# A two-layer hybrid backbone: the first half of the second one-hots made behind the top-k, in pairs, and stored three chunks later

### What does this kernel compute?

```python
def peer(h, w_q, subkeys, u, v):       # D_MODEL 1024, 8 heads, 128 x 128 = 16384 experts, top 16
    hb = h.reshape(n_tok // PEER_BLOCK, PEER_BLOCK, D_MODEL)
    def block(xb):                     # 128 tokens
        q = (xb @ w_q).reshape(PEER_BLOCK, PEER_HEADS, 2, PEER_QDIM // 2)
        s = jnp.einsum('thpd,hpkd->thpk', q, subkeys).astype(jnp.float32)
        s1, i1 = lax.top_k(s[:, :, 0], PEER_TOPK)
        s2, i2 = lax.top_k(s[:, :, 1], PEER_TOPK)
        cand = (s1[..., :, None] + s2[..., None, :]).reshape(...)
        cidx = (i1[..., :, None] * PEER_KEYS + i2[..., None, :]).reshape(...)
        sc, pos = lax.top_k(cand, PEER_TOPK)
        idx = jnp.take_along_axis(cidx, pos, axis=-1)
        g = jax.nn.softmax(sc, axis=-1).astype(xb.dtype)
        act = jax.nn.gelu(jnp.einsum('thkd,td->thk', u[idx], xb))
        return jnp.einsum('thk,thkd->td', g * act, v[idx])
```

### What was edited?

The 16 groups of the first 128 tokens were made at chunks 60, 62, ..., 90, and are now made two at a time at chunks 99 to 106; those of the last 128 tokens stay at chunks 107 to 122. Every store was issued five chunks behind its making, and is now issued three behind it. So the first 16 stores move from chunks 65, 67, ..., 95 to 102 to 109, two per chunk, and the last 16 from 112 to 127 to 110 to 125. The two loops allow for several groups in one chunk.

```diff
         RANK_AT, EXP_AT, ROUTE_AT = 3, (37, 86), (56, 104)
         HALF_GROUPS = GROUPS // 2
-        MAKE_AT = [60 + 2 * g for g in range(HALF_GROUPS)] + [107 + g for g in range(HALF_GROUPS)]
-        STORE_AT = [m + 5 for m in MAKE_AT]
+        MAKE_AT = [99 + g // 2 for g in range(HALF_GROUPS)] + [107 + g for g in range(HALF_GROUPS)]
+        STORE_AT = [m + 3 for m in MAKE_AT]
...
                         chunk(("u", pp, c))
-                        if c in STORE_AT:
-                            keep_hot2(pp, STORE_AT.index(c))
+                        for g in range(GROUPS):
+                            if STORE_AT[g] == c:
+                                keep_hot2(pp, g)
...
                         if c >= RANK_AT:
                             next(ranking, None)
-                        if c in MAKE_AT:
-                            one_hot2(pp, MAKE_AT.index(c))
+                        for g in range(GROUPS):
+                            if MAKE_AT[g] == c:
+                                one_hot2(pp, g)
```

### Where does the old version spend its time?

The page is one execution under the profiler, slowest core; times in us unless marked ns, Lnnn a source line. Parts: engine busy times, 40 slices in busy tenths (PEclk is TensorE's granted clock), DMA queues, the critical chain, the costliest instruction groups (busy, mean ns, idle before and its releaser), DMA issues.

```text
span 3706.1 us, 61475 instructions
## 1 busy us (share of the span) xinstructions
PE 3580.2 (97%) x22710; PEld 3119.2 (84%) x22710; DVE 2688.2 (73%) x5607; ACT 1948.8 (53%) x3730; POOL 181.4 (5%) x134
## 2 busy tenths in 40 slices
PE   7999999999999999999999999999899999999999
PEld 5886787888888899999988888888698887888888
DVE  4548733599967688888767776775765899786666
ACT  3345522566666555555556544534454666674443
POOL 0002000000004000000003100000100000050000
PEclk9999999999999999999999999999999999999999
DMA  5223222466777566667677666633044566745665
GB/s 206 80 69 127 96 93 95 129 182 186 212 226 240 165 186 184 186 197 209 195 206 234 189 188 199 203 118 114 10 162 137 176 187 203 223 154 174 185 186 170
DMA packets 169962, 618.73 MB, mean 167 GB/s; under 512 B 18992, under 2 KB 20528, under 8 KB 158000
## 3 DMA queue, kind: packets, MB, share of 16 engines
q1 hardware_dynamic: 169776, 616.51, 53.3%
HBM read 590.22 MB, written 26.21 MB: 166 GB/s over the span
## 4 chain that ended last, share of the span: by engine, by line
PE 81%; DVE 14%; ACT 2%; issue 1%; DMA 1%; SPq 0%; DVEq 0%; ACTq 0%
PE ps L625 52%; PE ps L1122 13%; PE ps L1140 9%; PE ps L1124 6%; DVE low L1878 4%; DVE arena L1878 3%; ACT arena L1324 1%; DMA hot_kept<-hot_made 1%; DVE hot_made L1878 1%; DVE arena L2430 0%; DVE arena L2421 0%; DVE ring_low L1878 0%; DVE arena L2423 0%; DMA ring<-wmod_in 0%; PE ps L864 0%
## 5 line engine op out<-in xcount | busy, mean ns | idle before, releaser
L1324 ACT ACTIVATE high<-ring 128x512 fp32r<-128x512 f32 x1632 | 1026.8, 632 | 1034.6 <-PE ps L625 468.7
L625 PE MATMUL ps<-h_pair,high 128*128 128x512 f32 x3456 | 1241.6, 399 | 25.8 <-DVE low L1878 14.0
L1878 DVE TENSOR_TENSOR low<-ring,high 128x512 fp32r<-128x512 f32 x1632 | 1072.0, 690 | 229.0 <-ACT high L1324 219.2
L625 PE MATMUL ps<-h_pair,low 128*128 128x256 f32 x3456 | 978.8, 283 | 0.0
L625 PEld LDWEIGHTS ps<-h_pair,high 128*128 128x128 f32 x3456 | 653.4, 189 | 188.4 <-DVE low L1878 29.3
L1122 PE MATMUL ps<-wt,high 128*128 128x512 f32 x2016 | 710.3, 398 | 5.7 <-DVE low L1878 5.7
L625 PEld LDWEIGHTS ps<-h_pair,low 128*128 128x128 f32 x3456 | 654.6, 189 | 0.0
L1124 PE MATMUL ps<-wt,low 128*128 128x256 f32 x2016 | 564.5, 280 | 0.0
L1324 ACT ACTIVATE arena<-ps 128x256 f32<-128x256 f32 (+2 forms) x659 | 275.5, 428 | 388.1 <-PE ps L625 334.8
L1122 PEld LDWEIGHTS ps<-wt,high 128*128 128x128 f32 x2016 | 380.1, 189 | 98.5 <-issue 3.0
L1878 DVE TENSOR_TENSOR arena<-ps,arena 128x256 f32<-128x256 f32 (+3 forms) x606 | 337.8, 561 | 77.1 <-PE ps L625 67.8
(11 more groups left out here) (204 smaller groups left out, 4279.0 us busy)
## 6 DMA issues: line engine op xcount, KB each, us to landing
ring<-u_in SPq DMA_DIRECT2D x384, 512.0 KB, 3.7
ring<-v_in SPq DMA_DIRECT2D x384, 512.0 KB, 3.6
ring<-win_in SPq DMA_DIRECT2D x54, 1024.0 KB, 4.9
ring<-wmod_in SPq DMA_DIRECT2D x24, 1024.0 KB, 5.0
ring<-wq_in SPq DMA_DIRECT2D x48, 512.0 KB, 3.7
hot_kept<-hot_made SPq DMA_DIRECT2D x96, 256.0 KB, 4.4
ring<-wmod_in SPq DMA_DIRECT2D x48, 512.0 KB, 5.0
hot_later<-hot_kept SPq DMA_DIRECT2D x90, 256.0 KB, 3.9
```

The source lines that it names most:

```text
L625: return pe.matmul(o, l_, r, start=first, stop=last)
L1324: return act.activation(o, i_, f, **kw_)
L1878: return dve.tensor_tensor(o, a, b, op)
```

### How fast was the old version?

| what | value |
|---|---|
| median of 3 runs | 3706.23 us (3695.01 to 3707.44) |
| profiled execution, its own time | 3707.92 us |
| its span in the trace | 3706.1 us |
| granted TensorE clock, mean | 0.986 |
| busy, TensorE / VectorE / ScalarE / GpSimd | 97% / 73% / 53% / 5% |
| chain that ended last: TensorE / VectorE / ScalarE / DMA | 81% / 14% / 2% / 1% |
| of it: making the second one-hots / landing of their stores | 1% / 1% |
| stores of second one-hots | 96 of 256 KB, median 4.4 us from issue to landing |

### What did the forecast say?

Beside the top-k, VectorE was taken to bound the passes over u alone, TensorE the pass over v and u together. 35 us lost and 23 gained made about 12 us slower, 3718 us, range 3688 to 3745.

### What happened to the run time?

Change in run time: +0.6%.

The changed kernel takes 3725.66 us (median of 8 runs, 3722.23 to 3736.47), against 3707.31 us before (8 runs, 3693.17 to 3714.74): ratio of the runs 1.006, 95% interval 1.0045 to 1.0076 (the two medians by themselves differ by 18.4 us, 0.49%). The profiled execution took 3736.47 us (span 3734.6 us) and is the longest of the eight.

The account below looks back on a forecast made before the run.

Parts of the forecast that it names:

- VectorE relieved beside the top-k: In the two passes over u alone, one-hots leaving the top-k stretch gain 7 us each, 14 in all.
- Stores two chunks earlier behind chunk 107: Second half of one-hots: shorter waits for stores, 6 us back in the joint pass, 3 in the other two passes.
- Two stores per chunk in the passes alone: Burst in each pass over u alone: landings delay loads, 22 us less 7 hidden, 15 us lost each, 30 in all.
- Two stores per chunk in the joint pass: Burst in the pass over v and u: 4.4 plus 2.5 us of landings against a 5.66 us chunk, 5 us lost.
- The strongest way to the other side: Burst stores land in 2.1 us, buffers hide most, 23 us gain stays, 3688 us; chance 0.15 of over 0.5% faster.

### Why was the prediction right, and which terms were off?

The main cause, first: the change makes the kernel 0.5 to 0.6% slower (3725.66 against 3707.31 us, 0.49% by these medians, 1.006 as the ratio of the runs) because it puts 16 stores into eight chunks, while SyncE issues a store only after the one before has landed and issues the next chunk's load only after that. With nothing changed but this, that is with up to four stores in flight, the kernel takes 3684.01 us instead of 3725.66, below the 3702.48 us that the kernel before took beside it (0.9947 of the kernel before, against 1.006).

- **Direction and size.** Forecast were 3718 us, 23 us gained and 35 lost, with the largest chance (0.53) on a change within 0.5%. Measured are 3725.66 us, at the edge of that band: inside by the medians, outside by the ratio. By chunks about 28 us were gained and 52 lost. So the loss was set 17 us too low and the gain 5 us, and that the second error took part of the first away is luck.
- **VectorE relieved beside the top-k: right, a bit small.** The step was that 11 us of one-hots leave a stretch in which VectorE is the bound, and TensorE's own time per chunk caps the gain at 7 us in each of the two passes that stream u alone. Measured are 9.1 and 9.2 us; TensorE does 559 matmuls per 100 us there instead of 515. The forecast's own times per chunk, 3.11 us beside the top-k and 2.81 behind it, give 9.6 us over the 32 chunks at which these one-hots were made; the 7 was set below that without a reason. In the pass that streams v and u together the forecast was nothing, and 0.6 us came.
- **Stores two chunks earlier behind chunk 107: right where it said 6 us, wrong where it said 3.** In the joint pass those chunks take 8.4 us less. With the earlier stores as the only change the same chunks take 6.8 us less, so most of it is the waits for late stores; the remaining 1.6 us belong to the changed kernel only and were not looked into. In the passes alone it gave 0.3 and -0.2 us in place of the 3 us that the forecast had for both, and as the only change 0.5 and 0.9 us. In the kernel before VectorE waited there too, 11 times for 7.4 us in the first of them, but TensorE was busy 40.00 of 40 us meanwhile (1044 to 1084 us), so there was little to gain.
- **Two stores per chunk in the passes alone: the mechanism right, 15 us forecast for each, 17.0 and 17.9 measured, partly by luck.** The step was 2 x 2.8 us of landings against a chunk of 2.81 us, for eight chunks 22 us, less 7 us that the loads' lead hides. The landings were a bit shorter, mostly 2.2 and 2.6 us in turn: the 16 of them took 41.5 us in the first of these passes, 19 us more than eight chunks of 2.81. As 17.0 us were lost, the lead hid an estimated 2 us and not 7; the two errors nearly cancel. That the cause is the wait for each landing in the queue that also issues the loads, and not the buffers, VectorE's time or the bytes, is shown by two kernels. With eight buffers instead of four the loss stays, 17.7 and 17.8 us. With four stores in flight it falls to 1.8 and 1.6 us, though the same bytes move (the DMA engines are then busy 0.94 of the time, 316 GB/s) and VectorE makes the same two one-hots per chunk.
- **Two stores per chunk in the joint pass: mis-sized, 5 us forecast and 16.8 measured.** The step set 4.4 + 2.5 us of landings against a chunk of 5.66 us and took the small difference, as if the landings only ran beside the chunks. They lie in a closed loop with them. SyncE issues the first store of a pair when the chunk two back is done; VectorE, which has four buffers, waits for both landings before it makes the low part that TensorE needs next; and TensorE's end of that chunk releases the next store. So over much of the burst landings and work are added up instead of overlapped: of the chain of waits from 1823 to 1885 us 46% are landings and 45% TensorE. Two changes each take away about half: with four stores in flight 7.0 us are left, with eight buffers 8.9 us, and with both 0.7 us.
- **A part that the forecast did not have: TensorE's clock.** While TensorE waits for landings its granted clock falls: 0.93, 0.96 and 0.90 in the three bursts of the changed kernel, against 1.00 with stores in flight. In the joint pass two blocks of 24 matmuls that otherwise take 2.87 us take 4.44 and 4.63 us, together 3.3 of the 16.8 us. In the first pass alone the chain of waits is 94% landings (1004 to 1052 us), so there the clock should cost little; no run sets it apart.

The strongest way to the other side was a burst hidden by the buffers, at 3688 us. It did not happen in the changed kernel, but it is nearly what the kernel does once the stores are no longer issued one by one (3684.01 us; 3682.07 us with eight buffers as well). So the idea of the change was sound, and the rule of one store at a time was what it ran into.

The Trainium skill, "DMA: Bandwidth & Descriptors", section "Anatomy of one DMA — SWDGE (gpsimd) path", gives a DMA, issued on another path than here, a nearly constant part of about 2.0 us, most of it the confirmation that the last byte has landed. The trace agrees that much of a landing is not movement, though not on the size: 256 KB at the 316 GB/s reached with stores in flight would be an estimated 0.8 us, and the shortest landing of such a store is 2.0 us in all.

### What carries over to other kernels?

When work is bunched into fewer steps, set the number of transfers per step times the landing of one, as their issue order allows it, against the time of a step: 2 x 2.4 us against 2.81 us made most of the loss in the passes that stream u alone. A wait inside the queue that also issues the loads is a wait of everything behind it; giving each transfer its own semaphore, so that several fly, was worth some 40 us here, while twice the buffers alone gave back about 8 us in the pass over v and u and nothing in the others. Where the engine that waits for a landing is also the one that feeds the next step, add the landing to the step and do not compare the two.

### What did the runs show of the hardware?

- Stores in flight together landed later each, 5.2 us against 2.4, and sooner in sum: 316 GB/s against 210 in the first pass alone, with no time lost by TensorE (32.00 us busy of 32).
- The granted clock of TensorE fell to the lower of its two levels, 1.2 GHz, for short times in the middle of a stretch of the first pass alone in which TensorE was busy for 39.31 of 48 us and never stood idle for more than 2.5 us. Before each fall it had been waiting for the low part of a chunk. The Trainium skill, "TensorE: Matmul & The Clock Gate", section "What's actually happening", says that activity releases the throttle; the rows agree, 0.93 here against 1.00 in the kernel with stores in flight, whose TensorE did not wait.
- The stream of v between the layers took 354.3 us in the profiled execution before and 358.7 us in the one after, with the same instructions. Each of the two streams of v that run alone took one of two lengths in the six traces, 353 to 354 or 358 to 360 us: the first was short before and with the earlier stores alone, and long in the four kernels that make in pairs; the second was long before, after and with eight buffers alone, and short in the other three (352.8 us). The difference is spread over nearly all chunks, some 2.78 us a chunk against 2.83. One trace of each kernel does not tell what sets it, and the change cannot be ruled out for the first stream.
